# A decoder trunk on eight cores: five of eight norm-sum matmuls replaced by fp32 additions on GpSimd

## What was changed

The squares of chunks 0 to 5 of a tile are added up by GpSimd in an fp32 buffer `nacc`, one for each of the tiles 0 and 1; the last addition writes the sum, in bf16, over the square of chunk 5. TensorE then sums that buffer and the squares of chunks 6 and 7. This is done for tiles 0 and 1 in the second norms, the first norms of layer 1 and the final norms; the first norms of layer 0 and the small tile 2 stay as they were. The sum of chunk 5 is issued later than before: one unit later in the output projection, and after matmul 16 of 22 instead of after matmul 8 in the down projection. A square of chunks 0 to 4 gives its buffer back when GpSimd has added it. GpSimd's additions stand at fixed places between its weight loads. `nacc` replaces a spacer (`lnrest`) in SBUF.

```diff
+        self.nacc = [sb(f"nacc{i}", [128, TW], F32) for i in range(2)]
...
+NADD = 6
+def added(kind, G, l, t):
+    return t.idx < 2 and not (kind == "n1" and l == 0)
...
     def norm_sum(kind, G, l, c, t):
         i = (kind, G.idx, l, t.idx, c)
+        first = NADD - 1 if added(kind, G, l, t) else 0
+        if c < first:
+            return
...
-            if c == 0 and b in freed:
+            if c == first and b in freed:
                 pe.wait_ge(*freed[b])
-        pe.wait_ge(S["sq"], i)
+        if added(kind, G, l, t) and c == NADD - 1:
+            pe.wait_ge(S["na"], i)
+        else:
+            pe.wait_ge(S["sq"], i)
         nc.tensor.matmul(K.bank[b][:, 0:t.n], lhsT=K.onesD[:, :], rhs=K.sq[sq_slot(K, i)][:, 0:t.n],
-                         start=(c == 0), stop=(c == NCH - 1)).then_inc(S["zsq"].hit(i), 1)
+                         start=(c == first), stop=(c == NCH - 1)).then_inc(S["zsq"].hit(i), 1)
...
-                while len(pend) > (0 if t.idx < 2 else 3):
+                while len(pend) > (3 if t.idx > 1 else pend[0][3] == NADD - 1 if pend else 0):
                     norm_sum(*pend.pop(0))
...
-                    while kc == 8 and pend and t.idx < 2:
+                    while kc in (8, 16) and pend and t.idx < 2 and (kc == 16 or pend[0][3] != NADD - 1):
                         norm_sum(*pend.pop(0))
...
-        sqs.append((S["ls"], key[1:]) if sig == "lsq" else (S["zsq"], key))
+        sqs.append((S["ls"], key[1:]) if sig == "lsq" else (S["na" if early else "zsq"], key))
...
+    def add_squares(count):
+        for _ in range(min(count, len(adds))):
+            kind, G, l, c, t = adds.pop(0)
+            i = (kind, G.idx, l, t.idx, c)
+            sq, acc = K.sq[sq_slot(K, i)][:, 0:t.n], K.nacc[t.idx][:, 0:t.n]
+            if last_add:
+                pool.wait_ge(*last_add.pop())
+            pool.wait_ge(S["sq"], i)
+            if c == 0:
+                P_.tensor_copy(out=acc, in_=sq).then_inc(S["na"].hit(i), 1)
+            else:
+                P_.tensor_tensor(out=sq if c == NADD - 1 else acc, in0=acc, in1=sq, op=ALU.add).then_inc(S["na"].hit(i), 1)
+            last_add.append((S["na"], i))
...
+        G = GROUPS[g]
+        if (kind, q) == ("uv", 1):
+            adds += [("n2", G, l, c, t) for c, t in by_tile(G) if t.idx < 2 and c < NADD]
+            add_squares(NADD + 2 if G.end == 1 else 2 * NADD)
+        elif (kind, q) in (("ug", 1), ("uv", 2)):
+            add_squares(2)
+        elif kind == "dn" and tag[4] == 0 and q > 1:
+            if q == 2:
+                nk, nl = ("n1", l + 1) if l + 1 < DEPTH else ("fin", 0)
+                adds += [(nk, G, nl, c, t) for c, t in down_units(G, l) if t.idx < 2 and c < NADD]
+            add_squares(2 * (q - 1))
+        elif kind == "za" and q < 2:
+            add_squares(5 - 4 * q)
```

More of the change, by code:

```diff
@@ L98 @@
         "sq sd sga cs zx sgb sgc lsq lm2 lln lsd av ag gl "
-        "rs hn fha fsa sha glu fhz fsz shz lvar lna lu lu2 cso et ps pb pm gat xo mask dcv vt1 vt gt1 gt hw hh am xd yf gam").split()
+        "rs hn fha fsa sha glu fhz fsz shz lvar lna lu lu2 cso et ps pb pm gat xo mask dcv vt1 vt gt1 gt hw hh am xd yf gam na").split()
 class P:
@@ L192, in __init__ @@
         self.lnB = sb("lnB", [128, MAXT], F32)
-        self.lnrest = sb("lnrest", [128, 4 * awid - 4 * MAXT])
+        self.nacc = [sb(f"nacc{i}", [128, TW], F32) for i in range(2)]
         with ExitStack() as six:
@@ L659, in act_program, with square @@
     sqs, sgs, accs, accgs, gls, rss = [], [], [], [], [], []
-    def square(key, src, n, sig):
+    def square(key, src, n, sig, early=False):
         i = len(sqs)
@@ L666, in square @@
         nc.scalar.activation(out=K.sq[i % 3][:, 0:n], in_=src, func=AF.Square).then_inc(S[sig].hit(key[1:] if sig == "lsq" else key), 1)
-        sqs.append((S["ls"], key[1:]) if sig == "lsq" else (S["zsq"], key))
+        sqs.append((S["ls"], key[1:]) if sig == "lsq" else (S["na" if early else "zsq"], key))
     def square_x(kind, G, l, c, t):
-        square((kind, G.idx, l, t.idx, c), K.x[:, c, t.lo:t.lo + t.n], t.n, "sq")
+        square((kind, G.idx, l, t.idx, c), K.x[:, c, t.lo:t.lo + t.n], t.n, "sq", added(kind, G, l, t) and c < NADD - 1)
     def root(kind, G, l, t):
@@ L1296, in gate @@
                          in1=K.gl[K.bk.get(("gl",) + i, 0)][:, 0:t.n], op=ALU.mult).then_inc(S["am"].hit(i), 1)
+    adds, last_add = [], []
+    def add_squares(count):
[11 more added lines that the diff above has]
+            last_add.append((S["na"], i))
     def gate_before(i):
@@ L1331, in pool_program @@
         done[0] += 1
+    add_squares(len(adds))
 def sp_program(K):
```

## What the kernel has to compute

```python
def rmsnorm(x, g):
    xf = x.astype(jnp.float32)
    y = xf * lax.rsqrt(jnp.mean(xf * xf, axis=-1, keepdims=True) + EPS)
    return (y * g.astype(jnp.float32)).astype(x.dtype)

def layer(x, ...):
    h = rmsnorm(x, norm1_g)
    z = h @ w_in
    ...
    x = x + m @ w_out                       # output projection
    h2 = rmsnorm(x, norm2_g)
    up = h2 @ w_up
    up, new_ffn = causal_dwconv(up, prev_ffn, ffn_dw)
    v, g = up[..., :D_FF], up[..., D_FF:]
    x = x + (jax.nn.gelu(g) * v) @ w_down   # down projection
    return x, new_conv, new_pool, new_ffn
```

## The kernel as it stood

| what | value |
|---|---|
| median of 3 runs | 2270.41 us (2269.27 to 2272.85) |
| the profiled execution's own time | 2270.02 us |
| its span (slowest core, core 7) | 2269.0 us |
| TensorE matmul busy | 2099.1 us, 93% |
| VectorE / ScalarE / GpSimd busy | 1267.3 / 898.3 / 392.1 us |
| TensorE's share of the chain of waits | 81% |
| mean granted TensorE clock, core 7 | 0.974 |

### Its profile

One profiled execution on the slowest core, in us unless ns is written; L12 is line 12 of the kernel. 1 busy time (PEld: TensorE's weight loads), 2 busy tenths in 40 slices (PEclk: granted clock), 3 DMA queues, 4 the chain that ended last, 5 costly groups with the idle time before them and its releaser, 6 DMA issues.

```text
span 2269.0 us, 39827 instructions; the slowest of 8 cores (2256.7 to 2269.0 us)
## 1 busy us (share of the span) xinstructions
PE 2099.1 (93%) x13440; PEld 1018.8 (45%) x13440; DVE 1267.3 (56%) x2360; ACT 898.3 (40%) x1775; POOL 392.1 (17%) x529
## 2 busy tenths in 40 slices
PE   5898999998998999997798899999979979999996
PEld 2343444443443444433454445555535534455553
DVE  3545477723646487623564548885137455588823
ACT  3235255512234255432235525553123363365511
POOL 1000024410000034400000002443000000044410
PEclk9999999999998999999899999999999999999998
DMA  7743444435652544445885243333376533333334
GB/s 145 177 100 62 75 75 75 73 67 113 153 107 41 84 80 80 80 116 99 190 190 131 66 74 60 72 57 72 73 142 146 132 57 67 57 57 59 71 74 93
DMA packets 82358, 212.06 MB, mean 93 GB/s; under 512 B 16272, under 2 KB 32400, under 8 KB 81808
## 3 DMA queue, kind: packets, MB, share of 16 engines
q0 software_dynamic: 38880, 133.71, 33.7%
q1 hardware_dynamic: 37392, 64.65, 11.1%
q10 hardware_dynamic: 5888, 11.16, 1.6%
HBM read 285.42 MB, written 16.78 MB: 133 GB/s over the span
## 4 chain that ended last, share of the span: by engine, by line
PE 81%; DVE 6%; issue 4%; ACT 4%; DMA 3%; ACTq 1%; DVEq 0%; SPq 0%; POOL 0%; POOLq 0%
PE bank L577 29%; PE bank L419 27%; PE bank L624 14%; PE bank L477 6%; PE bank L441 3%; DMA shift<-aext 2%; PE bank L408 2%; ACT sg L697 1%; ACTq L653 1%; DVE wsum L1148 1%; PE bank L491 1%; DVE sg L1171 1%; DMA xahead<-tokens 1%; DVE f L1148 1%; ACT sq L666 1%
## 5 line engine op out<-in xcount | busy, mean ns | idle before, releaser
L577 PE MATMUL bank<-h,wslot 128*128 128x512 bf16 x2816 | 616.1, 379 | 4.2 <-DVE x L1190 2.7
L419 PE MATMUL bank<-h,wslot 128*128 128x510 bf16 (+1 forms) x2880 | 576.2, 352 | 10.6 <-ACT sg L697 8.0
L577 PEld LDWEIGHTS bank<-h,wslot 128*128 128x128 bf16 x2816 | 271.3, 98 | 327.3 <-issue 6.1
L419 PEld LDWEIGHTS bank<-h,wslot 128*128 128x128 bf16 x2880 | 262.0, 98 | 298.2 <-issue 37.9
L1214 DVE SCALAR_TENSOR_TENSOR accg<-bank,fw,accg 128x510 f32<-128x510 f32 (+1 forms) x440 | 293.7, 668 | 102.4 <-ACT accg L872 101.9
L624 PE MATMUL bank<-act,wslot 128*128 128x510 bf16 (+1 forms) x1760 | 338.0, 349 | 0.0
L1295 POOL TENSOR_TENSOR act<-acc,gl 128x510 bf16<-128x510 f32 (+1 forms) x220 | 246.2, 1119 | 397.6 <-ACT gl L854 351.1
L1214 DVE SCALAR_TENSOR_TENSOR acc<-bank,fw,acc 128x510 f32<-128x510 f32 (+1 forms) x440 | 292.6, 665 | 11.5 <-ACT acc L872 11.0
L697 ACT ACTIVATE sg<-bank 128x510 f32<-128x510 f32 (+1 forms) x240 | 125.4, 531 | 296.3 <-PE bank L419 188.3
L666 ACT ACTIVATE sq<-x 128x510 bf16<-128x510 f32 (+1 forms) x176 | 97.7, 571 | 361.6 <-DVE x L1236 261.1
L624 PEld LDWEIGHTS bank<-act,wslot 128*128 128x128 bf16 x1760 | 160.9, 98 | 160.6 <-issue 1.6
(11 more groups left out here) (93 smaller groups left out, 1607.2 us busy)
## 6 DMA issues: line engine op xcount, KB each, us to landing
wslot<-w_up POOLq DMA_DIRECT2D x88, 512.0 KB, 6.6
wslot<-w_in POOLq DMA_DIRECT2D x80, 512.0 KB, 7.2
shift<-aext SPq DMA_DIRECT2D x240, 105.1 KB, 3.1
wslot<-w_down POOLq DMA_DIRECT2D x32, 512.0 KB, 6.9
shift<-aext SPq DMA_DIRECT2D x240, 65.6 KB, 2.8
wslot<-w_conv_out POOLq DMA_DIRECT2D x16, 512.0 KB, 8.3
wslot<-w_out POOLq DMA_DIRECT2D x16, 512.0 KB, 7.4
wslot<-w_down POOLq DMA_DIRECT2D x16, 384.0 KB, 9.4
```

The lines of the kernel that those rows point to most:

```text
L419: ins = nc.tensor.matmul(K.bank[b][:, 0:t.n], lhsT=w[:, kc, 128 * cc:128 * (cc + 1)], rhs=src[:, kc, t.lo:t.lo + t.n], start=(kc == 0), st ...
L577: return nc.tensor.matmul(K.bank[b][:, 0:2 + t.n if one else 10 * NWIN], lhsT=w[:, kc, 128 * cc:128 * (cc + 1)], rhs=rhs, start=(kc == 0), ...
```

## Forecast, written ahead of the run

TensorE was taken to bound the kernel wherever the change acts. 17.2 us of matmuls and 7.4 us of waits made 24.6 us, less 2 us for small stalls: 2248 us, 1.0% faster, range 2240 to 2264.

## Measured

Faster: a run takes 0.75% less time than it did.

The changed kernel takes 0.9925 of the time before, 95% interval 0.9901 to 0.9949: faster, by 17.0 us of 2271.51 us with 5.4 us to either side. Two executions took 2253.05 and 2255.38 us; in two others, at 2522.03 and 2543.99 us, the four cores of one die ran at a mean granted clock of 0.83 to 0.85, and the ratio leaves them out. The profiled execution took 2253.05 us, its span is 2252.0 us on core 7, the same core as before.

The account below looks back on a forecast made before the run.

Parts of the forecast that it names:

- The matmuls: Second, next first and final norms, tiles 0 and 1: 80 matmuls fewer on TensorE at 0.215 us, 17.2 us, all on the path.
- The wait at the start of tile 1: Output projections: TensorE's standstill for the first square of tile 1 goes, four stages at 1.85 us, 7.4 us.
- The adds' length: GpSimd's 96 operations, 1119 ns each, fit under a 1.72 us projection unit; chunk 5 is tight, 2 us off for stalls.
- The slower outcome: GpSimd's adds take 2 us or more, chunk 5 late in sixteen places, weight loads queue: about 2286 us; chance of slower 0.08.
- Nothing behind the stages hangs on another engine so tightly that the lead would be lost: After the changed stages: later waits follow TensorE's own work, so the time gained is kept; no size given.

## Afterwards

### Why the prediction was right in its time and wrong in one of its terms

**The matmuls.** It was said that 80 norm sums at 0.215 us of TensorE's stream are 17.2 us, all on the path. Right, and this is the main cause of the gain: the whole change measured 17.0 us (interval 11.6 to 22.5), against a kernel with the same adds on GpSimd but all 8 sums on TensorE it was 19 us faster, and one down projection became 2.2 us shorter for ten sums (74.2 to 72.0), with no wait in it before or after. The price was read from the distance between sums, 1.94 us for nine matmuls, not from the matmul's own 0.378 us, which would have given 30 us.

**The wait at the start of tile 1.** It was said that the standstill of 1.85 us in each of four output projections goes, 7.4 us. This step failed. The standstill left its place, and came back at the end of the same tile: 1.9 us for ScalarE's square before, 1.5 us for a square and 0.6 us for GpSimd after; 3.2 us before and 3.4 us after in a stage of group 1. It was expected that ScalarE would have caught up by then; but ScalarE waited for `x`, and `x` for VectorE. In no row of the kernel before did GpSimd's adds run beside the norm application, VectorE's product of `x`, the gain and the reciprocal root: it took at most 751 ns there, and up to 1644 ns beside the adds, and VectorE was busy 1281.1 us in place of 1267.3 for the same instructions. The updates of `x` wait behind these applications in VectorE's order. With the adds left out (and the squares of five chunks with them), the application was back at 751 ns at most, the standstills at the end of tile 1 were gone in all four output projections, and the kernel was 11.6 us faster than the changed one, of which 8.2 us are those waits. With the adds kept and the application moved behind the updates, they were gone as well, though in group 1 a longer one of 3.9 us at the small tile took their place.

**Who slows whom.** The application reads `x` and the reciprocal root, two fp32 operands in SBUF; all 20 applications over 800 ns ran beside an add. The update of `x` has one operand in PSUM, and stayed at 0.69 us beside the same adds (693 ns at most). GpSimd's adds, too, went from 1145 ns up to 1546. The Trainium skill, "SBUF — State Buffer", section "Who interferes with whom", states that a VectorE instruction with two SBUF inputs contends with a GpSimd instruction that reads SBUF, and that one with at most one SBUF input, outside the 2-port modes, does not. The trace agrees with both halves: 751 to 1644 ns for the one, 0.69 us unchanged for the other. The add's length had been taken from GpSimd's multiply of 1119 ns, which runs through the feed-forward block beside VectorE's taps; those have an operand in PSUM, and one over 510 columns takes 740 to 743 ns on average in both kernels. So that row held nothing on this collision.

**The adds' length.** It was said that an add fits under a projection unit and that chunk 5 is tight, with 2 us off for small stalls. The add measured 1.15 us against the 1.12 taken. In tile 0 chunk 5 was ready 0.4 us ahead of TensorE; the waits for GpSimd were 3.2 us in all, five of them, and the four in the output projections (0.5 or 0.6 us each) are gone where the updates of `x` come on time. The slower outcome, adds of 2 us with weight loads queued behind them, did not come: no wait of TensorE for a weight load was added.

**What was said to hold nothing.** "Nothing behind the stages hangs on another engine so tightly that the lead would be lost" looked only behind the stages; the lead was lost within them, to the engine that the change did not touch. On the other side the prediction missed a gain: at the next group's first norms TensorE had stood behind ScalarE's roots for the squares of `x`, and that wait shortened by 4.1 us. With the down projections changed alone the kernel gained 13.4 us, 8.6 us of matmuls and these 4.1.

**The sum.** 24.6 less 2 us were forecast, and 17.0 came, inside the range of 2240 to 2264 us. That it came so near is in part luck: a gain that was not foreseen, 4.1 us, stood in for over half of the 7.4 that failed. 17.2 of matmuls, none of the 7.4, and the 4.1 would be 21.3. Some 4 us are missing from that, less than the interval of 5.4 us to either side. By the traces most of them lie in the clock. On the profiled core the lead was 13.8 us at the end of group 1's down projection of layer 0 and 10.2 us at the next output projection, with TensorE's waits in between the same within half a microsecond each, and a granted clock of 0.94 in place of 1.00 in a stretch of 20 us and of 0.93 in place of 0.97 in one of 50 us, which is 3.2 us. The mean granted clock over the cores fell from 0.9745 to 0.9728, which on 2087 us of matmuls is 3.6 us (an estimate); in a second profile of the changed kernel it was 0.9718. Part of this comes with the moved standstills: in group 1's output projections the clock fell to 1.2 GHz behind them in 7 of 16 cases, and in 9 of 16 in the second profile, but never in the kernel before, in the one with the adds and all sums on TensorE, in the one with the down projections alone changed or in the one without the adds. What lowered it elsewhere stays open.

### What to carry to other kernels

When work moves to an engine that was idle, ask what runs at the same moment on its neighbours and with which operands: two SBUF inputs on VectorE beside a reading GpSimd took up to 2.2 times as long, an instruction with one PSUM input did not. Added on its own, such work may look free (the same adds with all sums left on TensorE: ratio 1.0001), and still cost once the change shortens the units around it: then more of it fell beside the slowed instruction (2.5 us in an output projection in place of 0.65), and VectorE had less slack to make up for it. The share of each was not tried. A wait that a change removes is a gain only if the next one in the same stage is farther off than the lead; read the order of the engine in between, here two applications between two updates, and not only its total. And look at the clock behind a moved standstill, not only at the standstill's length.

### What the runs showed of the hardware that was not expected

- VectorE's product of two fp32 SBUF operands, 510 columns: 743 ns in the median, up to 1644 ns beside GpSimd's fp32 adds; 751 ns at most without them. The same with `x` in place: 740 ns, up to 1643.
- GpSimd's add of fp32 and bf16 over 510 columns: 1154 ns in the median, up to 1546; its copy from bf16 to fp32: 608 ns.
- Against this, an operand in PSUM left VectorE's update at 0.69 us beside the same adds.
- Two standstills of TensorE of 0.5 and 1.55 us, one matmul apart, were followed by a granted clock of 1.2 GHz for 3.4 us in 7 of 16 cases in group 1, and one of 3.9 us by 6.8 us of it in 14 of 16.
